# Quarter-innermost tokens with triangular retention scores and values, and the swish and merge gates as fp32 column tiles with the sample on VectorE

## The diff under test

The tokens are ordered so that each 128-row tile of tokens holds every fourth place of the order instead of a contiguous run, so quarter b of the tokens is seen only by the queries at places b to 3 of each four; scores, decay and values use only those columns. The gates become fp32 with two column tiles (columns c to c+511 and c+512 to c+1023 of a group, own 64 tokens as stationary operand); the sample's row is multiplied by VectorE into an accumulator, summed by a matmul with a column of ones. The retention matmuls are placed between the gate blocks one block at a time, and ScalarE alone keeps the absorbed values.

```diff
@@ the order of the weight blocks @@
-    for i in range(4):
-        out += [(kind, 4 * i + j) for kind in ("ga", "gb") for j in range(4)]
+    for i in range(2):
+        out += [(kind, 8 * i + j) for kind in ("ga", "gb") for j in range(8)]
...
-SPLIT_KINDS = ("k0", "v0", "kvc", "zr", "ga", "gb", "a", "r", "o", "gate")
+SPLIT_KINDS = ("k0", "v0", "kvc", "a", "r", "o", "gate")
+HALF_KINDS = ("zr", "ga", "gb")
 SPLIT = [b for b in BLOCKS if b[0] in SPLIT_KINDS]
 DIRECT = [b for b in BLOCKS if b[0] not in SPLIT_KINDS]
-TILED = [b for b in BLOCKS if b[0] in ("qk", "vz", "qr")]
+TILED = [b for b in BLOCKS if b[0] in ("qk", "vz", "qr") + HALF_KINDS]
+HALVES = [("zr", 0), ("zr", 1), ("ga", 0), ("gb", 0), ("ga", 1), ("gb", 1)]
...
@@ TensorE @@
+    def seen(columns, b):
+
+        return columns.rearrange("p (h r q) -> p h r q", h=H, q=TB)[:, :, :, b:TB]
...
+        def halves(kind, i):
+
+            q = (kind, i // 8)
+            if i % 8 == 0:
+                pe.wait_ge(s_qfree[quad_no[q] % 2], quad_no[q] // 2)
+            w = block_in((kind, i)).rearrange("p (k c) -> p k c", k=2)
+            for kk in range(2):
+                k = 2 * (i % 8) + kk
+                for s in range(2):
+                    mm = pe.matmul(bank_of(q)[s * OWN:(s + 1) * OWN], u_own[:, k, 0:OWN], w[:, kk, s * CG:(s + 1) * CG],
+                                   start=(k == 0), stop=(k == KD - 1))
+            mm.then_inc(s_wused, 1)
...
+        def sample_rows(n):
+
+            kind, i = HALVES[n]
+            pe.wait_ge(*multiplied(kind, 8 * i + 7))
+            if n == 0:
+                pe.wait_ge(s_mfree, misc_no["probs"] + 1)
+            else:
+                pe.wait_ge(s_sumfree, n)
+            for s in range(2):
+                mm = pe.matmul(ps[s * OWN:s * OWN + 1, 7, :], ones[:, 0:1], acc_g[n % 2][:, s * CG:(s + 1) * CG], start=True, stop=True)
+            mm.then_inc(s_sum, 1)
...
-                    out, c = ps[:, 2 + r, :], slice(r * P, (r + 1) * P)
+                    out, c = ps[:, 2 + r, :], slice(r, T, TB)
...
-        def ret_scores(b):
-            if b == 0:
+        def ret_scores(b, these):
+            if b == 0 and 0 in these:
                 pe.wait_ge(s_urest, KD)
                 pe.wait_ge(s_kvcev, 2)
                 pe.wait_ge(s_qpa, 16)
                 pe.wait_ge(s_qpd, 16)
-            for k in range(KD):
-                mm = pe.matmul(ps[:, 2 + b, :].rearrange("p (h c) -> p h c", h=H), U[:, k, b * P:(b + 1) * P], qp[:, k, :, 0:OWN],
+            for k in these:
+                mm = pe.matmul(seen(ps[:, 2 + b, :], b), U[:, k, b:T:TB], qp[:, k, :, 0:OWN].rearrange("p h (r q) -> p h r q", q=TB)[:, :, :, b:TB],
                                start=(k == 0), stop=(k == KD - 1))
-            mm.then_inc(s_s, 1)
+            if KD - 1 in these:
+                mm.then_inc(s_s, 1)
 
         def ret_absorbed_values(d):
             pe.wait_ge(s_pr, 4)
             if d == 0:
                 pe.wait_ge(s_xn, 16 * TB)
             if d >= 4:
-                pe.wait_ge(*((s_pufd, d // 2 - 1) if d % 2 else (s_pufa, d // 2 - 1)))
+                pe.wait_ge(s_puf, d - 3)
             for b in range(TB):
-                mm = pe.matmul(ps[:, 2 + d % 4, :], x_rows[:, b, d * P:(d + 1) * P], pr[:, b, :], start=(b == 0), stop=(b == TB - 1))
+                mm = pe.matmul(seen(ps[:, 2 + d % 4, :], b), x_rows[:, b, d * P:(d + 1) * P], seen(pr[:, b, :], b), start=(b == 0), stop=(b == TB - 1))
...
-        quad(("zr", 0))
+        for j in range(8):
+            halves("zr", j)
         misc("probs")
-        quad(("zr", 1))
+        for j in range(4):
+            halves("zr", 8 + j)
+            if j == 1:
+                sample_rows(0)
         misc("values")
-        ret_scores(0)
         misc("state")
-        quad(("zr", 2))
-        ret_scores(1)
-        quad(("zr", 3))
-        ret_scores(2)
-        ret_scores(3)
+        for j in range(4):
+            halves("zr", 12 + j)
+            ret_scores(0, range(4 * j, 4 * j + 4))
+        for j in range(8):
+            halves("ga", j)
+            if j == 1:
+                sample_rows(1)
+            ret_scores(1, (2 * j, 2 * j + 1))
         misc("sdot")
-        for i in range(4):
-            for d in range(4 * i, 4 * i + 4):
-                ret_absorbed_values(d)
-            quad(("ga", i))
-            quad(("gb", i))
-        pe.wait_ge(s_pufa, 8)
-        pe.wait_ge(s_pufd, 8)
+        for j in range(8):
+            halves("gb", j)
+            if j == 1:
+                sample_rows(2)
+            ret_scores(2, (2 * j, 2 * j + 1))
+            ret_scores(3, (2 * j, 2 * j + 1))
+        for j in range(8):
+            halves("ga", 8 + j)
+            if j == 1:
+                sample_rows(3)
+            if j:
+                ret_absorbed_values(j - 1)
+        for j in range(8):
+            halves("gb", 8 + j)
+            if j == 1:
+                sample_rows(4)
+            ret_absorbed_values(7 + j)
+        ret_absorbed_values(15)
+        sample_rows(5)
+        pe.wait_ge(s_puf, KD)
...
@@ ScalarE @@
+        def gate_rows(n, out, function):
+
+            src, free = quad(HALVES[n])
+            c = HALVES[n][1] * 2 * CG
+            act.activation(out[0:OWN, c:c + CG], src[0:OWN], function, scale=rms_rows[0:OWN])
+            act.activation(out[0:OWN, c + CG:c + 2 * CG], src[OWN:2 * OWN], function, scale=rms_rows[OWN:2 * OWN]).then_inc(free, 1)
+
+        def gate_sample(n, out, function):
+
+            act.wait_ge(s_sum, n + 1)
+            c = HALVES[n][1] * 2 * CG
+            for s in range(2):
+                a = c + s * CG
+                act.activation(out[OWN:NC, a:a + CG], ps[s * OWN:s * OWN + 1, 7, :], function, scale=rs_s[s * OWN:s * OWN + 1])
+            act.drain().then_inc(s_sumfree, 1)
...
+        gate_rows(3, gb_n, ACT.Sigmoid)
+        for d in range(KD):
+            if d == 1:
+                gate_sample(3, gb_n, ACT.Sigmoid)
+            if d == 7:
+                gate_rows(4, ga_n, ACT.Sigmoid)
+            if d == 8:
+                gate_sample(4, ga_n, ACT.Sigmoid)
+            act.wait_ge(s_pu, d + 1)
+            act.activation(qp[:, d, :, 0:OWN], ps[:, 2 + d % 4, :].rearrange("p (h c) -> p h c", h=H), ACT.Copy, scale=gpre[:, d:d + 1])
+            act.drain().then_inc(s_puf, 1)
+        gate_rows(5, gb_n, ACT.Sigmoid)
+        gate_sample(5, gb_n, ACT.Sigmoid)
...
@@ VectorE @@
+            if j == 0 and kind in HALF_KINDS:
+                if group >= 2:
+                    dve.wait_ge(s_sum, group - 1)
+            elif j == 0 and group:
                 dve.wait_ge(s_scv if kind == "vz" else s_scq, group)
             for kk in range(n_k):
                 k = n_k * j + kk
-                u_k = u_near[:, k, NG1:NG1 + 1]
+                u_k = u_own[:, k, OWN:NC] if kind in HALF_KINDS else u_near[:, k, NG1:NG1 + 1]
                 if k == 0:
-                    dve.tensor_scalar(acc[:], w[:, kk, :], u_k, None, ALU.mult)
+                    dve.tensor_scalar(acc, w[:, kk, :], u_k, None, ALU.mult)
                 else:
-                    dve.scalar_tensor_tensor(out=acc[:], in0=w[:, kk, :], scalar=u_k, in1=acc[:], op0=ALU.mult, op1=ALU.add)
+                    dve.scalar_tensor_tensor(out=acc, in0=w[:, kk, :], scalar=u_k, in1=acc, op0=ALU.mult, op1=ALU.add)
...
+            dve.scalar_tensor_tensor(out=seen(pr[:, b, :], b), in0=seen(ps[:, 2 + b, :], b), scalar=rms2[:, b:b + 1],
+                                     in1=seen(decay[:, b, :], b), op0=ALU.mult, op1=ALU.mult)
             dve.drain().then_inc(s_pr, 1)
         decayed(0)
-        split_quad(("zr", 3))
-        for b in range(1, TB):
-            decayed(b)
+        for i in range(8):
+            times_sample("ga", i)
+        decayed(1)
         misc("sdot")
-        dve.tensor_scalar(sh8, ps[:, 7, 0:H], RK ** -0.5, None, ALU.mult)
+        dve.tensor_scalar(sh8, ps[:, 6, 0:H], RK ** -0.5, None, ALU.mult)
         dve.drain().then_inc(s_mfree, 1)
+        for i in range(8):
+            times_sample("gb", i)
...
@@ host: order of tokens and layout of the gate weights @@
-    return np.concatenate([t[t % 4 != c % 4], t[t % 8 == (c + 4) % 8], t[t % 8 == c]])
+    runs = t[t % 4 != c % 4], t[t % 8 == (c + 4) % 8], t[t % 8 == c]
+    return np.concatenate([r.reshape(TB, -1).T.reshape(-1) for r in runs])
...
+        elif kind in halves:
+            p, j = divmod(i, 8)
+            b = rows(w_in[:, halves[kind] + p * 2 * CG:halves[kind] + (p + 1) * 2 * CG], 2 * j, 2)
...
```

More of the change, by code:

```diff
@@ L98, in sbuf, with below @@
         return stack.enter_context(nc.sbuf_tensor(name, list(shape), dtype))
-    def below(name, *shape):
-        place = nc.sbuf_tensor(name, list(shape), F32R)
+    def below(name, *shape, dtype=F32R):
+        place = nc.sbuf_tensor(name, list(shape), dtype)
         tensor = place.__enter__()
@@ L107, in build @@
     ring = sbuf("weight_blocks", P, SLOTS, 2048)
+    acc_even = below("gate_products_even", P, 2 * CG, dtype=F32)
```

(84 more changed lines are left out.)

5 lines of the change are left out of this document (2 added, 3 removed).

## The computation

```python
u = rms_norm(h, g_pre)
z = einsum('bsd,de->bse', u, w_in)          # D = 2048, N_IN = 22528
qa, ka, va, za, qr, kr, vr, zr, ga, gb = split(z)
ya = dilated_attention(qa, ka, va) * silu(za)
# retention: o_t = q_t sum_(s<=t) gamma^(t-s) k_s^T v_s, causal: s > t has weight 0
scores = einsum('bihd,bjhd->bhij', q, k) * intra
inner  = einsum('bhij,bjhe->bihe', scores, v)
yr = group_norm(retention) * g_ret * silu(zr)             # zr: 2048 columns
merged = sigmoid(ga) * (ya @ w_a_out) + sigmoid(gb) * (yr @ w_r_out)   # ga, gb: 2048 columns each
h = h + rms_norm(merged @ w_o, g_post)
h = h + sigmoid(h @ w_ple_gate) * (p @ w_ple_proj)
```

## Where the time went without the edit

| what | value |
| --- | --- |
| measured time, median of 3 (lowest to highest) | 1138.57 us (1136.45 to 1139.86) |
| the profiled execution | 1140.5 us |
| its span, slowest core (all cores) | 1139.0 us (1128.6 to 1139.0) |
| TensorE matmul busy | 1051.9 us, 92% |
| VectorE busy / ScalarE busy | 693.2 us, 61% / 398.3 us, 35% |
| granted TensorE clock, by core | 0.962 to 0.972 |
| moved by DMA | 296.09 MB, mean 260 GB/s |
| first gate matmul (zr) begins | 603.92 us |
| first matmul of wv, after the last gate | 872.86 us |
| starts of matmuls within a split gate group | 612.02, 612.25, 612.48, 612.71 us |
| moved by DMA from 600 us to the end, summed over windows | 145 MB |
| values, state: time on TensorE between the gates | 8.24 us, 3.62 us |

### One profiled run, no edit

The page is one execution under the profiler, slowest core; times in us unless marked ns, Lnnn a source line. Parts: engine busy times, 40 slices in busy tenths (PEclk is TensorE's granted clock), DMA queues, the critical chain, the costliest instruction groups (busy, mean ns, idle before and its releaser), DMA issues.

```text
span 1139.0 us, 17076 instructions; the slowest of 8 cores (1128.6 to 1139.0 us)
## 1 busy us (share of the span) xinstructions
PE 1051.9 (92%) x5790; PEld 715.2 (63%) x5790; DVE 693.2 (61%) x1099; ACT 398.3 (35%) x687; POOL 67.3 (6%) x95
## 2 busy tenths in 40 slices
PE   3699999999999998949997999999999999889886
PEld 1277788788778878538994654455555555445443
DVE  4866655455556462453888354176557456999796
ACT  3411111011111111011117233086556334778685
POOL 2300100000000000000000100000000000100011
PEclk9789999999999998979998899999999999999998
DMA  8989888868877877781999883289979999999980
GB/s 262 319 301 276 247 269 249 278 230 242 253 250 242 252 233 242 223 254 77 304 276 350 277 281 148 77 259 272 269 261 339 332 313 278 345 334 314 341 315 17
DMA packets 40964, 296.09 MB, mean 260 GB/s; under 512 B 5193, under 2 KB 5217, under 8 KB 8477
## 3 DMA queue, kind: packets, MB, share of 16 engines
q1 hardware_dynamic: 36384, 253.78, 68.2%
q0 software_dynamic: 4496, 41.22, 12.2%
HBM read 290.49 MB, written 26.48 MB: 278 GB/s over the span
## 4 chain that ended last, share of the span: by engine, by line
PE 79%; DVE 10%; ACT 3%; issue 2%; DVEq 2%; DMA 2%; ACTq 1%; POOL 0%; SPq 0%; POOLq 0%
PE ps L404 9%; PE ps L360 9%; PE ps L361 8%; PE ps L374 7%; PE ps L376 6%; PE ps L375 6%; PE ps L347 5%; PE ps L667 5%; PE ps L572 5%; PE ps L678 5%; DVE weight_parts L975 4%; PE ps L564 3%; ACT weight_parts L770 2%; DVE sample_products_wide L995 2%; DMA _then_absorbed_then_tail<-x_t 2%
## 5 line engine op out<-in xcount | busy, mean ns | idle before, releaser
L975 DVE TENSOR_TENSOR weight_parts<-weight_blocks,weight_parts 128x512 fp32r<-128x512 f32 x496 | 339.0, 705 | 173.3 <-ACT weight_parts L770 161.1
L770 ACT ACTIVATE weight_parts<-weight_blocks 128x512 fp32r<-128x512 f32 x496 | 305.3, 630 | 382.4 <-PE ps L361 196.7
L374 PE MATMUL ps<-weight_parts,stationary_u_yr_h 128*65 128x512 f32 x320 | 130.8, 409 | 17.6 <-DVE weight_parts L975 15.2
L404 PE MATMUL ps<-weight_blocks,hen_ret_scores_then_proj 128*64 128x512 f32 (+1 forms) x640 | 129.8, 539 | 12.8 <-DVEq L1012 12.8
L361 PE MATMUL ps<-scaled_input_high,weight_parts 128*128 128x258 f32 x512 | 135.1, 285 | 0.0
L360 PE MATMUL ps<-scaled_input_high,weight_parts 128*128 128x256 f32 x512 | 134.4, 283 | 0.0
L375 PE MATMUL ps<-weight_parts,stationary_u_yr_h 128*65 128x512 f32 x320 | 128.2, 401 | 0.0
L376 PE MATMUL ps<-weight_parts,stationary_u_yr_h 128*65 128x512 f32 x320 | 128.1, 400 | 0.0
L995 DVE SCALAR_TENSOR_TENSOR sample_products_wide<-weight_blocks,hen_ret_scores_then_proj,sample_products_wide 128x1024 f32<-128x1024 f32 x90 | 117.0, 1300 | 6.0 <-issue 2.1
L360 PEld LDWEIGHTS ps<-scaled_input_high,weight_parts 128*128 128x128 f32 x512 | 98.0, 191 | 0.0
L361 PEld LDWEIGHTS ps<-scaled_input_high,weight_parts 128*128 128x128 f32 x512 | 97.5, 191 | 0.0
(11 more groups left out here) (246 smaller groups left out, 1195.0 us busy)
## 6 DMA issues: line engine op xcount, KB each, us to landing
weight_blocks<-w_main SPq DMA_DIRECT2D x234, 1024.0 KB, 8.9
_then_absorbed_then_tail<-x_t SPq DMA_DIRECT2D x4, 1026.0 KB, 10.3
weight_blocks<-w_kvc SPq DMA_DIRECT2D x4, 1024.0 KB, 10.1
es_then_rows_then_states<-x_n POOLq DMA_DIRECT2D x4, 1024.0 KB, 10.7
es_then_rows_then_states<-cache POOLq DMA_DIRECT2D x3, 1024.0 KB, 11.6
new<-cache POOLq DMA_DIRECT2D x3, 1016.0 KB, 11.6
es_then_rows_then_states<-state POOLq DMA_DIRECT2D x1, 2048.0 KB, 10.0
rs_out<-es_then_rows_then_states POOLq DMA_DIRECT2D x4, 512.0 KB, 3.8
```

Source lines behind the costliest of these rows:

```text
L374: pe.matmul(out, stat(1, k), hi, start=(k == 0), stop=False)
L404: mm = pe.matmul(ps[s * OWN:(s + 1) * OWN, bank, 0:width], u_near[:, k, OWN:2 * OWN], w[:, kk, s * width:(s + 1) * width], start=(k == 0), ...
L770: act.activation(parts[:, 0, p % PARTS, :], slot(b)[:, (p % 4) * CG:(p % 4 + 1) * CG], ACT.Copy).then_inc(s_hi, 1)
L975: dve.tensor_tensor(parts[:, 1, p % PARTS, :], slot(SPLIT[p // 4])[:, (p % 4) * CG:(p % 4 + 1) * CG], parts[:, 0, p % PARTS, :].bitcast(F3 ...
```

## A guess before measuring

TensorE was taken to bound the stretch from 604 to 873 us. The terms 1138.6 - 34 - 42 + 6 - 5 + 5 gave 1069 us; the prediction was 1068 us, between 1044 and 1094 us.

## On the chip

The kernel now needs 3.6% less time.

| | before | after |
| --- | --- | --- |
| time, median | 1139.21 us (1136.45 to 1148.71, 4 runs) | 1098.38 us (1096.9 to 1107.28, 4 runs) |
| span of the slowest core (all cores) | 1139.0 us (1128.6 to 1139.0) | 1097.0 us (1090.6 to 1097.0) |
| TensorE matmul busy | 1051.9 us | 995.0 us |
| VectorE / ScalarE busy | 693.2 / 398.3 us | 677.8 / 292.0 us |
| moved by DMA | 296.09 MB | 296.04 MB |

The ratio is 0.9644, with a 95% interval of 0.9568 to 0.9719. The kernel is 41 us faster; 71 us were forecast, and the time lies above the range.

The account below looks back on a forecast made before the run.

Parts of the forecast that it names:

- TensorE bounds the stretch, and its sum is the path: From 604 to 873 us TensorE has hardly any idle time; its sum falls from 269 to about 195 us.
- A few short waits at the start of the stretch go: At the start of the gate stretch, a few short waits vanish; the sum has a term of -5 us.
- VectorE stays below TensorE, I add 5 us: VectorE swaps 133 us of splits for 125 us of sample products; slots and queued small work add 5 us.
- 62.5% of the columns is 62.5% of the time, 42 us less: Scores and values: quarters need 4, 3, 2 and 1 quarters of the columns, 71 us of 113, 42 us less.
- The gates give back 34 us of TensorE: Gate matmuls: 133 us before, 98.8 us as fp32 in column tiles, so about 34 us less.
- The six pairs of sample sums add about 6 us: In the gate stretch, six pairs of sample sums add about 6 us.
- The 266 us after the gates stay: The 266 us after the gates stay as they are.
- The way in which it could have been slower: Strided stationary tiles triple the 0.23 us spacing of 192 head matmuls: 88 us lost, about 1157 us; slower had chance 0.03.

## Looking back

### Why the prediction was wrong in size and right in direction

The main cause of the measured outcome: the kernel is 41 us faster because TensorE has less to do between the first gate matmul and the first matmul of the value weights, which shortens that stretch from 267.7 to 225.5 us (mean of the cores). The triangular scores and values carry most of it: put alone into the kernel before they shorten the stretch by 31.6 us, to 236.1 us. The fp32 gates, in their new order, add 10.6 us on top, and with all columns kept in scores and values they bring 18.5 us. The two gains don't add up: 31.6 and 18.5 make 50.1, measured are 42.2 us. With the new gates in place the triangle takes 30.1 us of busy time off TensorE (mean of the eight cores, 232.7 to 202.6 us), but its waits for weight blocks grow from 6.7 to 13.8 us.

- **"TensorE bounds the stretch, and its sum is the path" failed.** It held before the change (8.0 us of waits on the profiled core) and no longer after it (24.2 us). This is the larger half of the error. The forecast set the 48 gate blocks in 195 us against a stream of 327 to 353 GB/s and took that for room. But the kernel before moved 66.7 MB in this stretch (248 GB/s for 268.8 us), copies and other loads included, and the same in 195 us asks for 342 GB/s. From 760 to 780 us the blocks came at only 113 GB/s, beside six 1 MB copies of cache rows from HBM to HBM that were started between 750 and 797 us, and TensorE then waited. With these copies left out the blocks came at 232 GB/s, the waits after 740 us vanished and the stretch fell by 7.8 us, the whole kernel to 1088.9 us. Part of the price is the clock: after the longest wait (4.65 us) a gate block took 3.68 us in place of 1.87, with a granted clock of 0.83 in that window and 1.00 without the copies; after a wait of 3.30 us it took no longer than usual. The Trainium skill (HBM Reference, Specifications) gives each core some 358 GB/s of its memory; the trace roughly agrees, the rows of before at a share of 1.00 show 327 and 353 GB/s (one 20 us window of another core, before the change, shows 376). Whether copies and blocks met at that limit or at the DMA engines no run here separates.
- **"A few short waits at the start of the stretch go" failed.** The waits for the halves of the splits went, and in the first 30 us TensorE stood 6.7 us for blocks instead. These stayed with the copies left out (6.8 us) and with VectorE's products left out (7.3 us). No run removed their cause; by the rates, which is an argument and no test, it is the stream: TensorE took the first five blocks in 8.80 us, one in 1.76 us, and at the 341 GB/s of the first 5.7 us a block of 1.05 MB takes 3.1 us.
- **"VectorE stays below TensorE, I add 5 us" was too little.** VectorE stayed below (134.8 us busy in the stretch against 204.6), and its products took a little less than forecast (90 of 1285 ns and 6 shorter ones, 120 us in place of 125). But they stand in its queue ahead of small work that TensorE needs: the first sum was waited for 4.7 us, and what hangs on the sample's probabilities came late. With all but the first product of each group left out the stretch fell by 7.8 us, although 13.4 us of waits for blocks stayed. So it is mostly the order in the queue that costs, and little the slots that VectorE holds.
- **A wait nobody priced:** TensorE stood for 3.9 us ahead of the fifth group of gates (1024 columns each), whose bank ScalarE emptied only after the last scores. It is in every run with the new order; that the order of ScalarE's work causes it is argued from the trace alone and was not tried.
- **"62.5% of the columns is 62.5% of the time, 42 us less" failed: about 26 us.** By the steps of the trace, scores and values take 86.9 us after the change, not 71; before it they took 113, of which 2.3 us were a lower clock in the first scores (15.98 us against 13.73 for the same work). A step of the values takes 2.60 us: 2.15 by its columns, 0.25 because one of each four columns is as slow as two of four (2.35 us when the columns form one run), and 0.20 because a step now stands between gate blocks (2.405 us when it doesn't, with the same columns). The scores pay the same kinds of excess: at most 2.8 of their 11 us come from strided stationary tiles.
- **"The gates give back 34 us of TensorE" was nearly right, on the low side.** A gate block takes 1.87 us between retention steps, 48 of them 90 us, against the 133 us of before and 98.8 us forecast.
- **"The six pairs of sample sums add about 6 us" was right:** they kept TensorE busy for 6.2 to 7.0 us.
- **"The 266 us after the gates stay" was right:** 267.3 before, 267.0 after, 266.7 to 267.9 in all runs.
- **The way in which it could have been slower,** strided stationary tiles that triple the head's keys and values, did not come: their loads rose from 204 to 315 ns, and the gate stretch still begins at about 601 us (600.5 before, mean of the cores).

The Trainium skill (SBUF — State Buffer, the note on cachelines in Door 1) says that accesses want at least two hits in a 16-byte line of SBUF and that PSUM has 8-byte lines, so that non-contiguous patterns slow matmuls. The trace agrees for the loads (every fourth float: 315 ns against 191) and for the narrowest matmuls of the values (one of four floats: 9.8 us against 6.1 for 32 instructions). It doesn't bear it out for three of four floats, where 10.32 us is what the columns alone give.

In sum, on the profiled cores: the terms of the forecast leave 199 us for the stretch (268.8 - 34 - 42 + 6 - 5 + 5), and it took 228.9 us, 30 us more. Busy time of TensorE in it was to be 193 us (262.9 - 34 - 42 + 6) and was 204.6 us, some 12 us more; its idle time (the stretch less the busy time) was to stay at 6 us and was 24 us, some 18 us more. Of the 12 us, scores and values are 16 over and the gates 9 under; the rest is small work and the clock, granted at 0.93 in the mean of the stretch against 0.96 before. The state's matmuls, 3.62 us before, took 6.20 us where it was 0.50 (645 to 650 us).

### What to carry to other kernels

When a change takes a quarter of the work off the engine that bounds a stretch, don't subtract its busy time and stop: look at the other streams of the same stretch in windows of some 20 us, with everything that DMA moves there and not only the weights (here six copies that had cost TensorE no wait before, in pairs and with slower use of the blocks, and cost 8 us after), and at small work that must pass a queue which has just been filled. Background copies are better placed where DMA has rest after the change, not where it had before; this was not tried here. Price a triangular cut by its narrowest piece: in the values, one of four floats costs like two of four.

### What was not expected of the hardware

- Changing on TensorE between 64-column tiles and full-width fp32 matmuls costs time on both sides: a step of values took 2.60 us between gate blocks and 2.405 us in a row, the full scores' step 3.62 us against 3.43 us with the same neighbouring stationary columns, and a gate block 1.87 us against 1.76 us (8.80 us for five in a row).
- A stationary fp32 tile of every fourth float loads in 315 ns in place of 191 to 204, but while the loads of the 128 score instructions took 11.5 us more (34.4 against 22.9), the scores took only 2.8 us more; the rest passed behind other matmuls.
- After a wait for a block of 4.65 us the next gate block took 3.68 us in place of 1.87, so that this wait cost more than its length; after one of 3.30 us it did not.
- Six copies of 1 MB from HBM to HBM halved the stream of weight blocks beside them: 2.26 MB in place of 4.63 MB in 20 us, with the copies (2.10 MB) taking 59% of the DMA engines' time.
